# An encoder layer on eight cores: the second norm of tiles 4 to 15 transposed through a scratch and transposing transfers, and later x loads

**Profile.** How to read it: one execution, slowest core, us unless ns; L and a number is a source line. 1 busy time by engine, 2 the same in 40 slices (tenths; PEclk the granted TensorE clock), 3 DMA queues, 4 the chain that set the end, 5 groups by cost and what they waited for, 6 DMA issues and landing times.

```text
span 970.1 us, 16483 instructions; the slowest of 8 cores (959.1 to 970.1 us)
## 1 busy us (share of the span) xinstructions
PE 936.8 (97%) x5686; PEld 447.6 (46%) x5686; DVE 392.4 (40%) x602; ACT 332.6 (34%) x540; POOL 255.3 (26%) x310
## 2 busy tenths in 40 slices
PE   4899899999999999999899999999999999999998
PEld 2465554445554445444344444444444444444443
DVE  3466448666655555786554211111111111111111
ACT  3366446477777786022232210011100111011100
POOL 5276658833322232744421500000000000000000
PEclk9799999999999999999999999999999999999999
DMA  9966545378636962786779991300022000310012
GB/s 196 230 160 128 91 102 114 77 154 181 161 83 126 211 144 82 174 207 204 211 201 223 171 152 44 123 7 1 1 87 87 1 1 1 118 56 0 1 45 86
DMA packets 62978, 107.78 MB, mean 111 GB/s; under 512 B 21937, under 2 KB 37809, under 8 KB 62514
## 3 DMA queue, kind: packets, MB, share of 16 engines
q1 hardware_dynamic: 50514, 69.89, 23.5%
q0 software_dynamic: 12384, 36.84, 23.2%
HBM read 107.84 MB, written 27.83 MB: 140 GB/s over the span
## 4 chain that ended last, share of the span: by engine, by line
PE 81%; DMA 9%; POOL 3%; DVE 3%; issue 2%; ACT 1%; SPq 0%; DVEq 0%; POOLq 0%; ACTq 0%
PE ps L572 31%; PE ps L666 16%; PE ps L462 12%; PE ps L339 9%; DMA out<-xt 5%; POOL rstd L1096 3%; DMA xt<-xe 3%; PE ps L542 3%; PE ps L414 2%; PE ps L438 2%; PE ps L479 2%; DMA gl<-gts 1%; PE ps L495 1%; PE ps L526 1%; DVE ssq L690 1%
## 5 line engine op out<-in xcount | busy, mean ns | idle before, releaser
L572 PE MATMUL ps<-hT,WGU 128*128 128x512 bf16 x1408 | 306.0, 379 | 0.0
L572 PEld LDWEIGHTS ps<-hT,WGU 128*128 128x128 bf16 x1408 | 137.6, 98 | 165.2
L1003 ACT ACTIVATE sgb<-ps 128x512 f32<-128x512 f32 x88 | 52.6, 597 | 359.6 <-PE ps L572 359.6
L806 DVE TENSOR_TENSOR uT<-ps,sgb 128x512 bf16<-128x512 f32 x88 | 60.8, 691 | 248.1 <-ACT sgb L1003 248.1
L666 PE MATMUL ps<-WD,uT 128*128 128x512 bf16 x704 | 152.6, 379 | 0.0
L462 PE MATMUL ps<-hT,wgr 128*128 128x512 bf16 x512 | 133.0, 382 | 0.4 <-DVE qq L705 0.4
L666 PEld LDWEIGHTS ps<-WD,uT 128*128 128x128 bf16 x704 | 68.9, 98 | 83.1
L1096 POOL TENSOR_TENSOR rstd<-ssq,mhalf 128x10 f32<-128x10 f32 (+2 forms) x36 | 94.4, 2623 | 40.1 <-DVE ssq L690 40.1
L1111 POOL TENSOR_SCALAR sg<-th 128x512 bf16<-128x512 f32 x64 | 41.0, 644 | 133.8 <-ACT th L952 86.2
L879 DVE TENSOR_TENSOR x2t<-ps,x2t 128x1024 f32<-128x1024 f32 x16 | 19.6, 1225 | 131.8 <-PE ps L666 131.8
L462 PEld LDWEIGHTS ps<-hT,wgr 128*128 128x128 bf16 x512 | 39.5, 97 | 51.8 <-issue 19.3
(11 more groups left out here) (104 smaller groups left out, 943.8 us busy)
## 6 DMA issues: line engine op xcount, KB each, us to landing
xt<-xe SPq DMA_DIRECT2D x29, 512.0 KB, 6.1
WGU<-w_gu POOLq DMA_DIRECT2D x22, 512.0 KB, 8.7
gts<-sg SPq DMA_DIRECT2D x64, 128.0 KB, 3.1
gl<-gts SPq DMA_DIRECT2D x32, 256.0 KB, 5.8
out<-xt SPq DMA_DIRECT2D x16, 512.0 KB, 7.7
x2t<-out SPq DMA_DIRECT2D x16, 512.0 KB, 3.7
out<-x2t SPq DMA_DIRECT2D x16, 512.0 KB, 2.7
WD<-w_dn POOLq DMA_DIRECT2D x22, 256.0 KB, 19.3
```

The lines of the kernel that those rows point to most:

```text
L572: ins = PE.matmul(bank(2 * s + half), lhsT=WGU[j][:, half, c, :], rhs=hT[:, c, u * 512:(u + 1) * 512], start=(c == 0), stop=(c == 7))
L806: DVE.tensor_tensor(out=uT[j][:], in0=bank(2 * s + 1), in1=sgb[s][:], op=ALU.mult).then_inc(s_u, 1)
L1003: ACT.activation(out=sgb[s][:], in_=bank(2 * s), func=AF.Silu).then_inc(s_silu, 1)
```

**Starting point.**

| measured | value |
|---|---|
| time, median of 3 runs | 969.51 us (966.55 to 1024.32) |
| the profiled execution | 971.16 us |
| its span, slowest core | 970.1 us (cores 959.1 to 970.1) |
| TensorE busy with matmuls | 936.8 us, 97% |
| VectorE, ScalarE, GpSimd busy | 40%, 34%, 26% |
| DMA share 540 to 560, 560 to 580 us | 0.98, 1.03 |
| TensorE's transposes of the second norm waiting for `h2b`, 380 to 570 us | 5.3 us, 3 times |
| SyncE's queue waiting for `out<-xt` before an x load, 380 to 620 us | 83.9 us, 12 times |

**Computes.**

```python
h = rms_norm(x, norm_mix)
q_a, k_a, v_a, q_b, k_b, v_b, g_a, g_b = split(h @ w_in)
A  = neighbourhood_attention(norm(q_a), norm(k_a), v_a)      # 2-D window
Bm = sliding_window_attention(norm(q_b), norm(k_b), v_b)     # +-128 tokens
y  = sigmoid(g_a) * (A @ w_branch_a) + sigmoid(g_b) * (Bm @ w_branch_b)
x  = x + y @ w_out
h  = rms_norm(x, norm_ffn)                                   # the second norm
x  = x + (silu(h @ w_gate) * (h @ w_up)) @ w_down            # the feed-forward layer
```

**Modification.** A scratch `h2s` in DRAM is added. For tiles 4 to 15 TensorE's `h2_turn` and ScalarE's `h2_copy` are left out; SyncE stores `h2b` to the scratch (tiles 4 to 13 five steps after the tile's second X step, 14 and 15 behind `STEPS`), and the next user of the same `h2b` waits for that store. When the down weights are in place, SyncE issues 12 transposing transfers from the scratch to `hT`; the first gate/up block of quarter u waits for its four. The x load of tile t + 4 moves from two steps to six steps after tile t's second X step, behind that step's other SyncE work.

```diff
+    h2s = nc.dram_tensor("h2s", [12, 128, 1024], BF16).ap()
...
+    HS_AT = {STEPS.index(("X", t, 1)) + 5: t for t in range(4, NT) if t < 14}
+    X2_AT = {STEPS.index(("X", t, 1)) + 6: t + 4 for t in range(NT - 4)}
     H2_AT = {STEPS.index(("X", t, 1)) + 2: t for t in range(NT)}
-    TR_AT = {STEPS.index(("X", t, 1)) + 5: t for t in range(NT)}
+
+    TR_AT = {STEPS.index(("X", t, 1)) + 5: t for t in range(4)}
...
-            if j == 0:
-                PE.wait_ge(s_h2T, 4 * u + 4)
+            if k == 0:
+                PE.wait_ge(s_h2T, 4)
+            elif j == 0:
+                PE.wait_ge(s_h2u[u], 64)
...
-                if u == 0 and j == NG + 2:
-                    h2_turn(14)
-                    h2_turn(15)
...
# VectorE's h2_scale and ScalarE's x2_square, which write h2b
-            if t >= 2:
+            if t >= 6:
+                DVE.wait_ge(s_h2st[t % 2], 16 * ((t - 6) // 2 + 1))
+            elif t >= 2:
                 DVE.wait_ge(s_h2tr, t - 1)
...
# GpSimd, ahead of the down weights 18 and 19
-        POOL.wait_ge(s_h2T, 16)
+        for i in range(2):
+            POOL.wait_ge(s_h2st[i], 96)
...
+        def h2_store(t):
+            SP.wait_ge(s_h2, t + 1)
+            SP.dma_start(out=h2s[t - 4], in_=h2b[t % 2][:]).then_inc(s_h2st[t % 2], 16)
+
+        def h2_load(t):
+            SP.dma_start(out=hT[:, :, t * 128:(t + 1) * 128], in_=h2s[t - 4],
+                         transpose=True).then_inc(s_h2u[t // 4], 16)
...
         for i, (kind, a, b) in enumerate(STEPS):
-            if i in H2_AT and H2_AT[i] + 4 < NT:
-                x2_load(H2_AT[i] + 4)
             if kind == "Y":
                 if 8 * a + b + 6 < 32:
                     gate_load(8 * a + b + 6)
             elif kind == "X" and b == 1:
                 x2_store(a)
+            if i in HS_AT:
+                h2_store(HS_AT[i])
+            if i in X2_AT:
+                x2_load(X2_AT[i])
+        h2_store(14)
+        h2_store(15)
         x2t_load(0)
         x2t_load(1)
+
+        SP.wait_ge(s_gmm, NGATE)
+        for i in range(2):
+            SP.wait_ge(s_h2st[i], 96)
+        for j in range(6):
+            SP.wait_ge(s_wd[j], 16 * min(4, NFC - 4 * j))
+        for t in range(4, NT):
+            h2_load(t)
         for tile in range(NT):
             SP.wait_ge(s_fin, tile + 1)
```

More of the change, by code:

```diff
@@ L254, in build_program @@
     s_h2, s_h2tr, s_h2T = sem("h2"), sem("h2tr"), sem("h2T")
+    s_h2st = [sem("h2st%d" % i) for i in range(2)]
+    s_h2u = {u: sem("h2u%d" % u) for u in range(1, 4)}
     s_wgu = [sem("wgu%d" % j) for j in range(11)]
@@ L654, in pe_program @@
                 if tile == 0:
-                    PE.wait_ge(s_h2T, 16)
+                    PE.wait_ge(s_h2T, 4)
                 elif tile == 1:
@@ L972, in x2_square @@
                 ACT.wait_ge(s_pvB, 16)
-            if t >= 2:
+            if t >= 6:
+                ACT.wait_ge(s_h2st[t % 2], 16 * ((t - 6) // 2 + 1))
+            elif t >= 2:
                 ACT.wait_ge(s_h2tr, t - 1)
@@ L1058, in act_program @@
                 silu(u, j)
-                if u == 0 and j == NG + 2:
-                    h2_copy(14)
-                    h2_copy(15)
     def pool_program():
```

**After the run.** Slower: a run takes 0.62% more time than it did.

| | before | changed |
|---|---|---|
| time, median | 969.51 us (7 runs, lowest 965.88) | 974.57 us (7 runs, 972.91 to 976.36) |
| span of the profiled execution, slowest core | 970.1 us (cores 959.1 to 970.1) | 974.0 us (cores 961.2 to 974.0) |

The ratio is 1.0062, 95% interval 1.0045 to 1.0078: about 0.6% slower, where 961 us was forecast.

A forecast was written before the change was run, and what follows sets the result against it. The prediction took TensorE, with its fixed product order, as the bound: 5.3 us of transposes, 5.3 us of waits and about 1 us of slower products gained, some 3 us lost: about -8 us, 961 us, range 952 to 977.

The forecast's parts named there:

- Fewer transposes, 12 x 0.44 = 5.3 us: On TensorE, 12 of the 16 sets of eight transposes go, each 0.44 us until the next product: 5.3 us gained.
- The old waits for a norm: TensorE's 5.3 us of waits before three transpose sets vanish, plus about 1 us of slower products after the longest.
- The loop of store, square, rstd and scale: Third tile's norm awaits the store's landing; two-tile loop about 14 us, like TensorE's two tiles; a few us may return.
- -11.5 + 3: Forecast's sum: 11 to 12 us gained at most, some 3 us lost again, about -8 us, giving 961 us.
- That slack is gone, some 3 us back: Down weights land near 580, down products start at 585.9; TensorE 11 us ahead and more traffic cost some 3 us.
- The other side that was named, 985 us: Reads hold SyncE's queue, delaying residual loads and second-quarter gating, or store loop lags a few us per tile pair: about 985 us.

**Why the prediction was wrong.**

**The main cause.** The kernel got slower by 0.6%, from 969.5 to 974.6 us, because the stores of the normalized tiles go out of two buffers only: the square of tile t + 2 has to wait until the store of tile t has landed, and GpSimd, VectorE and TensorE queue up behind it. With four buffers, and the same stores, reads and x loads, the kernel took 960.5 us in place of 974.6: the two buffers cost 14.1 us. ScalarE's waits for a landing, 23.8 us on the profiled core, were gone. The rest of the change is a gain of 1.0%, 960.5 against 969.9 us before.

**Fewer transposes, 12 x 0.44 = 5.3 us: right in size.** In the stage from the first gate/up to the first down product six sets are gone, and it shrank from 92.5 to 89.8 us on every core, 2.7 us = 6 x 0.445. In the stage ahead of it, from the first output product to the first gate/up product, the other six are gone, and its shortest undisturbed time fell from 83.7 to 81.0 us, the same 2.7. In the time less is seen: 963.4 us with the later x loads alone, 960.5 us with the transposes gone too and four buffers. In the profiled execution of the latter the slowest core entered the first stage last, at 401.8 us, and took 83.3 us for it, with two waits for a residual of 1.6 us in all, where the other seven took 81.0 to 81.2 us.

**The old waits for a norm would go, 5.3 us and about 1 us of slower products: right.** With the later x loads alone, and all tiles still transposed by TensorE, the kernel took 963.4 us, 0.64% or about 6 us less than before. SyncE's gate loads no longer stand behind an x load that waits for a store, and the stage from the first output product to the first gate/up product takes 83.7 to 83.9 us on all cores, where it reached 91.8.

**The loop of store, square, rstd and scale turns "about as fast as TensorE's two tiles" and gives "a few us" back: this is the step that failed.** The loop was seen, but it was priced too low: it was put at about 14 us, and in the sum of the forecast, -11.5 + 3, all that comes back is the 3 us that were also named for the down weights, so the loop stood there at next to nothing. For the landing 5 to 8 us were taken, around the median of a 512 KB store; the two stores that the chain runs through landed after 9.68 and 13.01 us. And the loop has a part that was not named: the next store stands in SyncE's queue behind a gate load and an x store, which wait for VectorE. SyncE after (start, length, issue):

```profile
450.64 0.39 SPq L1299 DMA_DIRECT2D h2s<-h2b  x1
...
467.38 0.34 SPq L1307 DMA_DIRECT2D out<-xt  x1
468.67 0.32 SPq L1289 DMA_DIRECT2D gl<-gts  x1
469.08 0.43 SPq L1299 DMA_DIRECT2D h2s<-h2b  x1
...
489.60 0.36 SPq L1299 DMA_DIRECT2D h2s<-h2b  x1
```

These are the stores of tiles 4, 6 and 8. VectorE:

```profile
462.77 2.14 DVE L805 SCALAR_TENSOR_TENSOR h2b<-xt,rs,gvec 128x1024 bf16<-128x1024 f32 x1 [5.67 <-POOL rs L1141]
464.83 0.68 DVE L795 TENSOR_TENSOR xt<-ps,xt 128x512 f32<-128x512 f32 x1
...
484.54 2.14 DVE L805 SCALAR_TENSOR_TENSOR h2b<-xt,rs,gvec 128x1024 bf16<-128x1024 f32 x1 [8.12 <-POOL rs L1141]
486.61 0.68 DVE L795 TENSOR_TENSOR xt<-ps,xt 128x512 f32<-128x512 f32 x1
```

Tile 6's norm is written by 464.91 and its store issued at 469.08, 4.2 us later. From store to store the loop took 18.4 us (9.7 to the landing, 4.6 from there until the next norm is written, 4.2 until it is issued) and 20.5 us (13.0, 4.6 and 2.9). TensorE needs 13.8 us for two tiles (four pairs of a branch and an output step at 3.45 us, as from 475.46 to 478.92). The excess, 4.6 and 6.7 us, is not hidden, since the norm stands in VectorE's order ahead of the residual that frees the output banks: TensorE waited 4.33 and 4.90 us, 9.2 us together. With about 5 us of slower products behind these waits (next paragraph) that is about the size of the 14.1 us that two buffers cost.

**The waits also cost clock.** In the forecast the clock stood only as a gain, about 1 us for the slower products behind the longest of the old waits. On the profiled core the stage from the first output product to the first gate/up product took 98.2 us, 17.0 more than the 81.2 that most cores take with four buffers. 11.1 of it are waits, the 4.33 and 4.90 us and one of 1.92 us that ended with a late x load. Of the other 5.8 us, 5.2 are products at the lower clock: from 465.65 to 472.01 us, and again from 487.43 to 493.15 us, TensorE did what takes 3.45 us at full speed. In the change (first fence: a stretch, PE, PEld, DVE, ACT, POOL busy, granted clock, DMA share, GB/s) and with four buffers (second):

```profile
460.00:480.00 20.00, 15.67 (x61) 6.25 (x58) 11.64 (x14) 2.30 (x4) 7.61 (x10) 0.83 0.77 209
480.00:500.00 20.00, 15.10 (x60) 6.19 (x59) 13.00 (x15) 3.45 (x6) 8.46 (x11) 0.83 0.53 188
```

```profile
460.00:480.00 20.00, 19.53 (x89) 8.66 (x91) 15.71 (x20) 3.45 (x6) 10.89 (x14) 1.00 0.95 274
480.00:500.00 20.00, 19.95 (x92) 8.71 (x92) 11.53 (x16) 6.53 (x10) 6.20 (x11) 1.00 0.84 217
```

A mean of 0.83 is a mixture of full speed (2.4 GHz, 1.00) and half (1.2 GHz, 0.50): from 465 to 468 us the granted clock was 0.50, from 472 to 475 us again 1.00. The eight products at 465.65 and at 487.43, right behind the waits of 4.33 and 4.90 us, took 3.57 us instead of 1.89, and those behind the wait of 1.92 us did not slow down. The Trainium skill, "TensorE: Matmul & The Clock Gate", Part 1, says that the throttled clock is the default and that activity releases it. The trace agrees: the clock was at half behind the two long waits and rose again while products ran.

**"That slack is gone, some 3 us back" for the down weights: wrong, it costs nothing.** The weights were forecast to land near 580 us, so that a TensorE ahead of its old time would wait for them. In the change the weights were issued until 556.9 us and the down products began at 589.8 us with no wait; with four buffers, where TensorE came to them between 567 and 575 us, the stage from the first gate/up to the first down product still took 89.8 to 89.9 us.

**The other side that was named, 985 us, had two branches.** One, the 12 reads holding SyncE's queue and so the second quarter, did not come: they were issued in 16.3 us, landed after 4.2 us (median), and TensorE went into the second quarter without a wait. The other, the store loop lagging per tile pair, is what happened. It came to 974.6 us and not to 985. It was put among the unlikely cases with a landing of 5 to 8 us, near a median over all stores, while the chain runs through the late ones.

**What stays open.** Why one store to the scratch landed after 3.0 us and another after 13.0 was not isolated. The DMA engines were 1.02 busy in the flight of the 9.68 us store and 0.99 in that of the 13.01 us store (469.1 to 482.1 us), but 0.64 in the flights of two stores that landed after 3.1 and 3.0 us. The share alone doesn't tell it, as it was 0.94 in the flight of one that landed after 4.0 us. GpSimd issued two loads of gate/up weights at 468.11 and 471.19, one just ahead of the 13.01 us store and one inside its flight. The Trainium skill, "Trainium Kernel Development and Optimization", Key Constraints, says that transfers issued from the SyncE, ScalarE and GpSimd queues run on the same 16 engines and interleave. The trace fits that, but no run here took the weights away.

**What to carry to other kernels.**

When a buffer that a compute engine used to release is handed to a transfer, price the release by the slowest landing on the path plus the issuing queue's delay, go once round the loop, and compare it with the time of the slowest engine for as many tiles as there are buffers. If it doesn't fit with room, add buffers: here two more turned a loss of 0.6% into a gain of 1.0%. And look at what stands in an in-order issuing queue ahead of each transfer; moving a load that waits for a store behind the others was worth about 6 us by itself.

**What the runs showed of the hardware.**

- The size of a store hardly told its landing in this stage: the 256 KB stores landed after 7.6 us (median; 3.0 to 13.0), the 512 KB stores after 7.7 us (median; 2.7 to 19.7).
- Transposing reads of 256 KB from DRAM were issued in 1.28 us each and landed after 4.2 us (median); issued back to back they held up no product.
- Two stalls of TensorE in a dense stage cost more than their length: on the profiled core the products behind the waits of 4.33 and 4.90 us ran in part at a granted clock of 0.50 and took 5.2 us longer; behind a wait of 1.92 us none slowed down.
